# A decode layer on one Trainium2 core: 256 of 1088 tokens leave the dense expert dots and use fetched rows of a turned weight table

## The chip, the cores and the metric

The kernel is one launch on one core of a Trainium2 chip. The metric is the device time of that launch in microseconds (us), lower is better. Engines are named as in the profile: PE is TensorE (PEld its weight loads), DVE is VectorE, ACT is ScalarE, POOL is GpSimd, SP is SyncE, which only issues DMAs here.

## The reference, cut to what matters

One layer for 1024 prompt tokens and 64 sample tokens (T = 1088), d_model 1024: a token mixer (attention beside an SSD scan, merged and projected out), then PEER, a lookup among 16384 one-neuron experts, then a final norm. The change concerns PEER:

```python
qh = (xb @ peer_w_query).reshape(-1, 8, 2, 128)
s1 = einsum('thd,kd->thk', qh[:, :, 0], keys1); s2 = ...         # 128 keys each
v1, i1 = top_k(s1, 16); v2, i2 = top_k(s2, 16)
vals, flat = top_k(v1[..., :, None] + v2[..., None, :], 16)      # 16 of 256
e = i1[flat // 16] * 128 + i2[flat % 16]
g = softmax(vals)
act = gelu(einsum('thkd,td->thk', peer_u[e], xb))                # 128 rows of u per token
out = einsum('thk,thkd->td', g * act, peer_v[e])
```

## The kernel before, in words

`build` runs phases one behind the other, each a block in which the five engines have programs of their own and meet at semaphores; a barrier ends each block.

- `project_phase`: h @ w_in in 11 turns of four 128-column units (`RING` 4). Matmuls are f16 in three products (high and low parts), 72 per unit (`product`, L394). Per turn DVE finds the largest weight of the next turn (`found`, L700), ACT and DVE split the next weights in two parts (L619, L721; `split`), ACT evicts three banks per unit (L645). Behind the turns PE makes v and dt for 9 token tiles in f32 (L601, L606).
- Beside it runs `Sweep`: POOL loads 64 of the 128 chunks of u (512 KB each, 128 partitions x 1024) into a ring of two, and DVE reduces each to its largest magnitude (L322). A load waits only for DVE's reduction of the chunk two before. PE has nothing to do with it.
- `attend_phase`, `ssd_phase`: not touched by the change.
- `merge_phase`: 16 steps for 8 output chunks. Eight branch steps have 12 matmuls with wa (L1943) and 24 with wb (L1949) in f32, eight mix steps have 24 (L1960). At the end of each step DVE evicts, and then sweeps five more chunks (the other 64 of u and 16 of w_query), whose next loads POOL then issues.
- `query_phase`: queries and key scores in 16 columns of tiles; the scores of all 9 token tiles go to memory.
- `dots_phase`: 128 chunks of u in order. For each, PE multiplies the f16 parts with all 1088 tokens in three splits (384, 384, 320), 72 matmuls (L381, `dot_ps`), ACT applies gelu and stores it, ACT and DVE split chunk n+2. Beside it, for one token tile per 14 chunks (`HALF_TURN`), DVE makes the top-16 choice (`select`, pieces 0 to 12), builds one-hots for 16 tokens at a time (`onehots`), and PE turns them to a dense weight table `w` for 832 tokens (`TD`, L2415). DVE also sweeps v, one chunk of 128 per u chunk (L2699).
- `sums_phase`: for 832 tokens dense sums over `w`, gelu and v (L381, `totals_ps`). For the other 256 tokens POOL fetches, 256 times, one gelu value per partition (L3097) and one row of v per partition (L3104), and DVE adds the row times its coefficient (L3040).
- `final_phase`: the last norm and the stores.

The orders are written out by hand: `due`, `ONEHOT_AT` and the pieces say beside which chunk each step stands, and each engine runs its own queue strictly in order. The one wait of the old sweep is:

```python
def gpsimd(self, pool):
    for n in range(self.count + len(self.also)):
        if n >= self.ring:
            pool.wait_ge(self.swept, n - self.ring + 1)
```

Of the kernel before, what the change touches and what calls it, by code (L numbers as in the profile page):

```python
# [23 lines left out]
ALU = mybir.AluOpType  # L24
ACT = mybir.ActivationFunctionType
AX = mybir.AxisListType
# [39 lines left out]
NROWS = 2 * FULL  # L66
ROW_W = T - TD
# [3 lines left out]
LEAD, TURN, TAIL = 8, 28, 8  # L71
HALF_TURN = TURN // 2
SWEPT = NK // 2

# [9 lines left out]
C_ONE, C_NEG, C_NTRI, C_TRI, C_STRICT, C_ID, C_IOTA, C_BTRI, C_BSTRICT, C_SEQ, C_PAIR, C_TOK, C_SIDE = (  # L84
    0, 128, 256, 384, 512, 640, 768, 896, 960, 1024, 1032, 1096, 1098)
NCONST = 1100
# [42 lines left out]
def constants():  # L129
# [17 lines left out]
    c[:, C_TOK], c[:, C_TOK + 1] = TS + p, np.where(p < TS, TS + P + p, p - TS)  # L147
# [5 lines left out]
def build(nc, a):  # L153

    with ExitStack() as top:
# [6 lines left out]
        def keep(name, shape, dt=F32):  # L162
# [11 lines left out]
            u_tops=keep("u_tops", [P, NK + 2 * EH]),  # L174
            units=keep("units", [P, 8]),
        )
        with nc.sbuf_tensor("dt_tok", [P, TILES + 1, SH], F32) as s["dt_tok"]:
# [16 lines left out]
        a["sc"] = nc.dram_tensor("tmp_sc", (TILES + 1, P, 2 * EH, NK), F32, kind="Internal").ap()  # L194
        a["g"] = nc.dram_tensor("tmp_g", (NK, P, TD), F32, kind="Internal").ap()
        a["g_rows"] = nc.dram_tensor("tmp_g_rows", (NK, P, ROW_W), F32, kind="Internal").ap()
        s["row_v"], s["row_g"] = keep("row_v", [P, NROWS], U32), keep("row_g", [P, NROWS], U32)
        s["row_gate"] = keep("row_gate", [P, NROWS])
# [93 lines left out]
class Sweep:  # L292

    STEP = 8

    def __init__(self, nc, ctx, sem, name, a, s, first, count, ring, spare, step=STEP, also=()):
        self.a, self.s, self.first, self.count, self.ring = a, s, first, count, ring
        self.step, self.also = step, also  # L300
        fresh = ring - len(spare)
        own = ctx.enter_context(nc.sbuf_tensor(name + "_sweep", [P, fresh, KC * P], F32)) if fresh else None
        self.buf = spare + [own[:, r, :] for r in range(fresh)]
# [3 lines left out]
    def gpsimd(self, pool):  # L307
        for n in range(self.count + len(self.also)):
            if n >= self.ring:
                pool.wait_ge(self.swept, n - self.ring + 1)  # L310
            src = self.a["u"][self.first + n] if n < self.count else self.a["w_query"][self.also[n - self.count]]
            pool.dma_start(self.buf[n % self.ring], src.rearrange("p k e -> p (k e)")).then_inc(self.loaded[n % self.ring], 16)  # L312

    def vector(self, dve, turn, k):

        r = k % self.ring
        dve.wait_ge(self.loaded[r], turn * (16 * self.step // self.ring) + 16 * (k // self.ring + 1))
# [2921 lines left out]
```

## Time and profile before

| what | value |
| --- | --- |
| median of 3 runs | 4723.21 us (4721.45 to 4727.89) |
| span of the profiled execution | 4720.1 us |
| PE busy | 4462.5 us, 95% of the span |
| DVE / ACT / POOL busy | 2881.6 / 1338.1 / 913.8 us |
| mean granted TensorE clock | 0.965 of full speed |
| DMA | 859.52 MB, mean 182 GB/s |

The profile gives no time of the profiled execution beyond its span, from the first to the last instruction; the median of the runs lies 3.1 us above that span. The span is read by stages, each a stretch in which one block runs. In a row of a table by stretches the columns are: the stretch, its length, busy time of PE, PEld, DVE, ACT and POOL with instruction counts, the mean granted clock (1.00 is 2.4 GHz, 0.50 is 1.2 GHz), the DMA engines' busy share and GB/s.

### The profile page before, as it was taken

How to read it: one execution, taken by the hardware profiler on the slowest of the kernel's cores; microseconds unless marked ns; L12 is line 12 of the kernel's file. 1: busy time of each engine (PE TensorE's matmuls, PEld its weight loads, DVE VectorE, ACT ScalarE, POOL GpSimd, SP SyncE). 2: the span in 40 equal slices, each digit the busy share in tenths (PEclk: the TensorE clock that was granted, in tenths of full speed). 3: DMA queues.
4: the chain of work that ended last, by engine and by line, in shares of the span. 5: the costliest groups of instructions: out<-in, count | busy, mean ns of one | idle time of the engine just before them, and what ended most of it. 6: DMA issues, size and time to landing. Idle time of an engine off the chain costs nothing. (4 is left out here: it accounts for less than half of the span.)

```text
span 4720.1 us, 71047 instructions
## 1 busy us (share of the span) xinstructions
PE 4462.5 (95%) x26288; PEld 2684.0 (57%) x26288; DVE 2881.6 (61%) x5144; ACT 1338.1 (28%) x1823; POOL 913.8 (19%) x982
## 2 busy tenths in 40 slices
PE   6999988999888997999999999999996999999997
PEld 2666643444555665666666666666663555555554
DVE  4456413444865454256667666665536888888885
ACT  3223213333211003224444444443222222222221
POOL 0000103322000110000000000000005656666650
PEclk8999989999978998999999999999998999999998
DMA  4543523331545562245554555555438888888881
GB/s 184 177 149 128 181 58 94 85 86 45 162 137 207 204 212 89 77 148 180 189 192 171 201 191 183 182 200 182 151 119 308 301 297 293 300 293 299 291 289 48
DMA packets 398289, 859.52 MB, mean 182 GB/s; under 512 B 42626, under 2 KB 233730, under 8 KB 389186
## 3 DMA queue, kind: packets, MB, share of 16 engines
q1 hardware_dynamic: 274786, 474.82, 30.1%
q0 software_dynamic: 78752, 283.31, 17.7%
q10 hardware_dynamic: 44480, 97.93, 5.5%
q8 instruction: 151, 2.47, 0.2%
q14 instruction: 120, 0.98, 0.1%
HBM read 677.90 MB, written 178.03 MB: 181 GB/s over the span
## 5 line engine op out<-in xcount | busy, mean ns | idle before, releaser
L381 PE MATMUL dot_ps<-h_parts,u_parts 128*128 128x384 f16 (+1 forms) x9216 | 1454.0, 317 | 7.9 <-PEq L2050 5.4
L381 PEld LDWEIGHTS dot_ps<-h_parts,u_parts 128*128 128x128 f16 x9216 | 893.1, 98 | 499.6 <-issue 8.6
L381 PE MATMUL totals_ps<-act_parts,v_parts 128*128 128x416 f16 x6144 | 1085.1, 340 | 36.8 <-DVE act_parts L3010 28.8
L381 PEld LDWEIGHTS totals_ps<-act_parts,v_parts 128*128 128x128 f16 x6144 | 602.1, 98 | 518.5 <-issue 33.4
L394 PE MATMUL in_ps<-h_parts_in,in_parts 128*128 128x384 f16 (+1 forms) x3168 | 493.0, 318 | 4.7 <-DVE in_parts L721 4.5
L2686 DVE SCALAR_TENSOR_TENSOR u_parts<-u_chunks,units,u_parts 128x1024 f16<-128x1024 f32 x126 | 161.8, 1284 | 517.6 <-ACT u_parts L2470 517.6
L2479 ACT ACTIVATE gelu<-dot_ps,units 128x384 f32<-128x384 f32 (+1 forms) x384 | 216.3, 564 | 804.1 <-PE dot_ps L381 803.6
L394 PEld LDWEIGHTS in_ps<-h_parts_in,in_parts 128*128 128x128 f16 x3168 | 309.4, 98 | 182.3 <-DVE in_parts L721 4.6
L3097 POOL DMA_INDIRECT row_value<-tmp_g_rows,row_g x256 | 305.2, 1192 | 394.0 <-POOLq L2344 316.2
L2945 ACT ACTIVATE v_parts<-v_group,units 128x1024 f16<-128x1024 f32 x128 | 136.9, 1138 | 772.7 <-PE totals_ps L381 740.1
L3104 POOL DMA_INDIRECT rows_in<-in_v,row_v x204 | 285.8, 1401 | 229.9 <-DVE row_sums L3040 98.5
L3021 DVE SCALAR_TENSOR_TENSOR h<-totals_ps,sum_unit,h 128x416 f32<-128x416 f32 x388 | 247.3, 647 | 135.0 <-PE totals_ps L381 134.3
L2399 POOL DMA_DIRECT2D tmp_w<-h x26 | 13.9, 534 | 1471.1 <-ACT h L2507 1471.1
L2507 ACT ACTIVATE h<-w_ps 128x512 f32<-128x512 f32 x208 | 219.5, 1055 | 0.0
L1243 DVE TENSOR_SCALAR soft<-z_ps,bias_v 128x128 f32<-128x128 f32 (+2 forms) x96 | 59.1, 616 | 216.6 <-PE z_ps L1103 215.3
L2470 ACT ACTIVATE u_parts<-u_chunks,units 128x1024 f16<-128x1024 f32 x126 | 144.5, 1147 | 130.4 <-issue 75.9
L978 POOL DMA_DIRECT2D vp<-in_cache_v x256 | 137.5, 537 | 179.9 <-issue 179.9
L381 PE MATMUL query_ps<-h_parts,wq_parts 128*128 128x384 f16 (+1 forms) x1008 | 157.1, 317 | 2.3 <-issue 2.3
L3004 DVE SCALAR_TENSOR_TENSOR v_parts<-v_group,units,v_parts 128x1024 f16<-128x1024 f32 x128 | 158.5, 1278 | 0.2 <-ACT v_parts L2945 0.2
L2699 DVE TENSOR_REDUCE v_tops<-v_sweep 128x1024 f32 (+1 forms) x128 | 154.2, 1207 | 0.5 <-DVE row_gate L2722 0.4
L312 POOL DMA_DIRECT2D merge_sweep<-in_u x64 | 33.9, 530 | 529.9 <-POOLq L1481 288.0
L2999 DVE TENSOR_TENSOR w_groups<-w_groups,gelu_in 128x832 f32<-128x832 f32 x128 | 125.1, 1017 | 18.0 <-DMA gelu_in<-tmp_g 18.0
(371 smaller groups left out, 5294.2 us busy)
## 6 DMA issues: line engine op xcount, KB each, us to landing
u_chunks<-in_u SPq DMA_DIRECT2D x128, 512.0 KB, 5.6
v_sweep<-in_v SPq DMA_DIRECT2D x128, 512.0 KB, 4.7
v_group<-in_v SPq DMA_DIRECT2D x31, 2048.0 KB, 8.4
tmp_g<-gelu ACTq DMA_DIRECT2D x128, 416.0 KB, 2.7
tmp_w<-h POOLq DMA_DIRECT2D x26, 2048.0 KB, 8.1
w_groups<-tmp_w SPq DMA_DIRECT2D x32, 1664.0 KB, 11.7
gelu_in<-tmp_g SPq DMA_DIRECT2D x31, 1664.0 KB, 8.9
merge_sweep<-in_u POOLq DMA_DIRECT2D x64, 512.0 KB, 7.8
```

The costliest lines, as they stand in the source:

```text
L381: mm = pe.matmul(bank, left(x), right(y), start=first and x == 0 and y == 0, stop=last and x == 1)
L394: mm = pe.matmul(bank(q), left(x), right(y, t0, n), start=first is not None and x == 0 and y == 0, stop=last is not None and x == 1)
L978: pool.dma_start(vp[:, q, j, :], src).then_inc(v_in[part], 16)
L2470: act.activation(u16[:, 0, r, :, :], u[:, r, :, :], ACT.Copy, scale=units[:, U_SCALE:U_SCALE + 1]).then_inc(u_hi, 1)
L2479: act.activation(gl[:, r, t0:t0 + n], ps[:, q, 0:n], ACT.Gelu_apprx_tanh, scale=units[:, DOT_UNIT:DOT_UNIT + 1]).then_inc(gelu_done, 1)
L2507: act.activation(w_stage[:, r, :, k:k + 4].rearrange("p e t -> p t e"), w_ps[:, n % 4, :].rearrange("p (t e) -> p t e", e=NK), ACT.Copy, s ...
L2686: dve.scalar_tensor_tensor(u16[:, 1, r, :, :], u[:, r, :, :], units[:, U_SCALE:U_SCALE + 1], u16[:, 0, r, :, :], ALU.mult, ALU.subtract).t ...
L2699: dve.tensor_reduce(out, swept[:, r, :], AX.X, ALU.max, apply_absolute_value=True).then_inc(v_swept, 1)
L3004: dve.scalar_tensor_tensor(v16[:, r, 1, j, :], v[:, r, j, :], units[:, V_SCALE:V_SCALE + 1], v16[:, r, 0, j, :], ALU.mult, ALU.subtract).t ...
L3021: dve.scalar_tensor_tensor(x, ps[:, bank(at), 0:n], sum_unit[:, :], x, ALU.mult, ALU.add).then_inc(held_taken if held(at) else sum_taken, 1)
L3097: pool.indirect_dma_start(value[:, n:n + 1], None, a["g_rows"].rearrange("e p (t o) -> (e p t) o", o=1), bass.IndirectOffsetOnAxis(s["row_ ...
L3104: pool.indirect_dma_start(row[n % RR], None, a["v"].rearrange("g p j d -> (g p j) d"), bass.IndirectOffsetOnAxis(s["row_v"][:, n:n + 1], a ...
```

## The change

The 256 tokens that already took their v rows by fetching now take their u products that way too.

- While the 128 chunks of u pass for the sweep (64 in `project_phase`, 64 in `merge_phase`), PE now transposes each (8 transposes of 128x128 f32, in two fills of a bank), ACT copies the fills to SBUF and stores the chunk as rows to `tmp_u_rows` (512 KB per chunk).
- The sweep of v (128 chunks) leaves `dots_phase`: 64 chunks go beside the u chunks of `project_phase`, 36 beside its nine v/dt tiles (4 each), 28 into `query_phase` (2 per column from the third on).
- `query_phase` keeps the scores of the two fetched tiles (`BLOCKS` 2) in SBUF and makes their top 16 of 128 there.
- `dots_phase` multiplies 832 tokens only, in two splits of 416: 48 matmuls per chunk in place of 72. POOL fetches 256 times 128 rows of u, and DVE multiplies each with the token's h and sums it (`dot_row`). One tile is chosen per 16 chunks in place of 14. ACT issues the stores of `w` in place of POOL.
- `sums_phase` fetches no gelu values any more.

The core of the diff:

```diff
+class Turned:
+    FILLS = 2
+    def load(self, pool, n, src):
+        if n >= self.sweep.ring:
+            pool.wait_ge(self.turned, (n - self.sweep.ring + 1) * self.FILLS)
+        self.sweep.load(pool, n, src)      # which waits for swept >= n - ring + 1
+    def tensor(self, pe, turn, per, k, fill):
+        at = k * self.FILLS + fill
+        if fill == 0:
+            self.sweep.wait_loaded(pe, turn, per, k)
+        pe.wait_ge(self.taken, turn * (per * self.FILLS) + at + 1)
+        for j in range(4):
+            mm = pe.transpose(bank[:, j * P:(j + 1) * P], src[:, col:col + P], ident)
+        mm.then_inc(self.turned, 1)
+    def scalar(self, act, turn, per, k, fill, first=0):
+        act.wait_ge(self.turned, turn * (per * self.FILLS) + at + 1)
+        act.copy(self.rows[:, slot, fill * 512:(fill + 1) * 512], bank).then_inc(self.taken, 1)
+        if fill == self.FILLS - 1:
+            act.dma_start(to, self.rows[:, slot, :]).then_inc(self.stored[slot], 16)
...
 # project_phase
-                sweep.gpsimd(pool)
+                for n in range(SWEPT):
+                    to_rows.load(pool, n, a["u"][n].rearrange("p k e -> p (k e)"))
+                    v_sweep.load(pool, n, a["v"][n // GRP, :, n % GRP, :])
+                for n in range(V_STEPS, V_STEPS + V_TAIL):
+                    v_sweep.load(pool, n, a["v"][n // GRP, :, n % GRP, :])
...
+                            if swept is not None and k % 2 == 0:
+                                to_rows.tensor(pe, swept, PASS, 2 * u + k // 4, k // 2 % 2)
...
+                        for f in range(2 * Turned.FILLS):
+                            to_rows.scalar(act, swept, PASS, 2 * u + f // 2, f % 2)
...
+                    for k in range(4):
+                        v_sweep.vector(dve, 0, PASS, V_STEPS + t * 4 + k)
...
 # merge_phase
-        EACH = 5
+        PASS = 4
...
+                for n in range(SWEPT):
+                    to_rows.load(pool, n, a["u"][SWEPT + n].rearrange("p k e -> p (k e)"))
+                    if n % PASS == PASS - 1:
+                        query_sweep.load(pool, c, a["w_query"][c].rearrange("p k e -> p (k e)"))
...
+                            turn_fill(i * 2 + u, j)
...
+                                if k in (1, 4) or k == 6 and j < NS - 1:
+                                    turn_fill(i * 2 + (KC + u), 3 * j + (1, 4, 6).index(k))
...
-                        for k in range(EACH):
-                            sweep.vector(dve, i, EACH * u + k)
+                        passing(i * 2 + u)
...
 # dots_phase
-                    for q, (t0, n) in enumerate(SPLITS):
+                    for q, (t0, n) in enumerate(DSPLITS):
...
+                for n in range(NROWS):
+                    if n >= RR:
+                        pool.wait_ge(row_dotted, n - RR + 1)
+                    pool.indirect_dma_start(row[n % RR], None, a["u_rows"]..., row_u[:, n:n + 1])
...
+                def dot_row(n):
+                    dve.wait_ge(row_in[n % RR], 16 * (n // RR + 1))
+                    dve.tensor_tensor_reduce(x, x, h_tok[n // FULL], 1.0, 0.0,
+                                             ALU.mult, ALU.add, row_dot[:, n:n + 1]).then_inc(row_dotted, 1)
...
+        ROWS_TURN = (3, 1, 2, 1, 1, 2, 2, 3, 1, 3, 2, 2, 1, 1, 3, 3)
```

PE's queue in the mix steps of `merge_phase`. Before, the 24 matmuls of a step stand together (`merge_ps` is the accumulator, wb the weights):

```order
L1957 ISA
L1960 MATMUL merge_ps<-h,wb 128x384 x16
L1960 MATMUL merge_ps<-h,wb 128x320 x8
L1957 REGISTER_ALU
L1960 MATMUL merge_ps<-h,wb 128x384 x16
L1960 MATMUL merge_ps<-h,wb 128x320 x8
```

and now the transposes of the passing u chunk (`merge_sweep`) stand between them, from the second matmul on:

```order
L2062 ISA
L2065 MATMUL merge_ps<-h,wb 128x384 x2
L316 ISA
L349 ISA
L354 MATMUL merge_turn_ps<-const,merge_sweep 128x128 x4
L2065 MATMUL merge_ps<-h,wb 128x384 x3
L349 REGISTER_ALU
L354 MATMUL merge_turn_ps<-const,merge_sweep 128x128 x4
L2065 MATMUL merge_ps<-h,wb 128x384 x2
L349 REGISTER_ALU
L354 MATMUL merge_turn_ps<-const,merge_sweep 128x128 x4
```

So PE meets the first chunk of a step two matmuls into it (four in a branch step).

DVE's queue at the end of a branch step of `merge_phase` as it is now (`h` is the merged result, `u_tops` the sweep's output). It differs from before in four chunks of u and one of w_query in place of five of one ring:

```order
L2117 TENSOR_TENSOR h<-h,part 128x320
L316 ISA
L324 ISA
L324 TENSOR_REDUCE u_tops<-merge_sweep 128x1
L324 ISA
L324 TENSOR_REDUCE u_tops<-merge_sweep 128x1
```

The reductions stayed behind the step's last eviction (L2117), while PE's use of the same buffers moved into the step.

DVE's queue at the end of a turn of `project_phase`. Before (`in_parts` are the split weights, `rstd` and `proj_sweep` the ring of u), two chunks of u stood behind each split:

```order
L725 REGISTER_ALU
L721 SCALAR_TENSOR_TENSOR in_parts<-in_ring,scales_in,in_parts 128x1024
L317 REGISTER_ALU
L322 ISA
L322 TENSOR_REDUCE u_tops<-rstd 128x1
L322 ISA
L322 TENSOR_REDUCE u_tops<-proj_sweep 128x1
```

and now (`proj_v_sweep` is the ring of v):

```order
L801 REGISTER_ALU
L797 SCALAR_TENSOR_TENSOR in_parts<-in_ring,scales_in,in_parts 128x1024
L324 ISA
L324 TENSOR_REDUCE u_tops<-proj_sweep 128x1
L801 REGISTER_ALU
L797 SCALAR_TENSOR_TENSOR in_parts<-in_ring,scales_in,in_parts 128x1024
L324 REGISTER_ALU
L324 TENSOR_REDUCE v_tops<-proj_v_sweep 128x1
L324 REGISTER_ALU
L324 TENSOR_REDUCE v_tops<-proj_v_sweep 128x1
```

Behind the turn's last split now stand two chunks of v; six of the turn's eight chunks of u, which all stood among the four splits, moved ahead of them.

## Rows read from the trace of the kernel before

**Rows 1.** The page's first line.

```profile
span 4720.1 us, 71047 instructions
```

**Rows 2.** Busy time by stage; columns as named under the table above.

```profile
92.00:591.00 499.00, 495.72 (x3196) 313.10 (x3197) 261.01 (x346) 138.63 (x219) 32.87 (x62) 0.99 0.45 156
591.00:678.00 87.00, 77.63 (x292) 42.09 (x290) 1.65 (x10) 6.86 (x13) 0.10 (x1) 0.96 0.10 34
1451.00:1640.00 189.00, 177.76 (x578) 110.10 (x576) 93.21 (x119) 1.35 (x3) 18.55 (x35) 0.97 0.51 193
1803.00:2030.00 227.00, 219.42 (x1395) 150.82 (x1395) 63.24 (x90) 54.68 (x88) 0.00 (x0) 0.99 0.27 87
2031.00:3550.00 1519.00, 1516.53 (x10904) 999.77 (x10902) 944.78 (x2442) 588.97 (x759) 13.88 (x26) 1.00 0.52 177
```

**Rows 3.** Groups by line: count | busy us, mean ns of one | idle before, releaser.

```profile
L381 PE MATMUL dot_ps<-h_parts,u_parts 128*128 128x384 f16 (+1 forms) x9216 | 1454.0, 317 | 7.9 <-PEq L2050 5.4 <-ACT gelu L2479 2.5
L2566 DVE FIND_INDEX8 top_i<-top,sc_tile 128x8 uint32<-128x128 f32 x144 | 41.1, 285 | 0.0
L2699 DVE TENSOR_REDUCE v_tops<-v_sweep 128x1024 f32 (+1 forms) x128 | 154.2, 1207 | 0.5 <-DVE row_gate L2722 0.4
L3040 DVE SCALAR_TENSOR_TENSOR row_sums<-rows_in,row_coef,row_sums 128x1024 f32<-128x1024 f32 x102 | 130.2, 1277 | 1.5 <-DVE row_sums L3040 0.5
```

**Rows 4.** PE in the sums: four transposes between dense matmuls (start us, duration us).

```profile
4650.17 0.60 PE L2916 MATMUL totals_ps<-const,h 128*128 128x128 f32 x4
4650.61 4.38 PE L381 MATMUL totals_ps<-act_parts,v_parts 128*128 128x416 f16 x24
4654.83 0.60 PE L2916 MATMUL totals_ps<-const,h 128*128 128x128 f32 x4
```

**Rows 5.** Timeline of the merge, end of the first branch step.

```profile
1486.50 7.48 PE L1943 MATMUL merge_ps<-o_all,wa 128*128 128x384 f32 x24
...
1488.03 5.72 DVE L322 TENSOR_REDUCE u_tops<-merge_sweep 128x1024 f32 x5
...
1489.54 0.53 POOL L312 DMA_DIRECT2D merge_sweep<-in_u  x1 [54.14 <-DVE u_tops L322]
```

**Rows 6.** Timeline of the merge, end of the first mix step.

```profile
1657.20 1.53 DVE L1856 SCALAR_TENSOR_TENSOR x_again<-merge_ps,mod,x_again 128x384 f32 x3 [9.88 <-PE merge_ps L1960]
...
1659.37 4.60 DVE L322 TENSOR_REDUCE u_tops<-merge_sweep 128x1024 f32 x4
1660.88 0.53 POOL L312 DMA_DIRECT2D merge_sweep<-in_u  x1 [12.73 <-DVE u_tops L322]
```

**Rows 7.** Loads of merge_sweep, issue to landing: branch steps, then mix steps.

```profile
DMA to landing us min/median/max: 5.3/9.1/10.1
```

```profile
DMA to landing us min/median/max: 3.7/5.4/6.1
```

**Rows 8.** Busy time around PE's long idle in the merge.

```profile
1463.00:1467.00 4.00, 0.00 (x0) 0.00 (x0) 3.96 (x3) 0.00 (x0) 0.00 (x0) 0.53 0.47 200
...
1470.00:1472.00 2.00, 1.91 (x3) 1.18 (x4) 0.04 (x1) 0.00 (x0) 0.00 (x0) 0.50 0.03 8
1472.00:1474.00 2.00, 2.00 (x5) 1.08 (x4) 0.00 (x0) 0.00 (x0) 0.00 (x0) 0.62 0.00 0
```

**Rows 9.** Project: ACT evicts and splits; DVE's last split and its next search.

```profile
140.14 1.47 ACT L645 ACTIVATE stage<-in_ps,unit_in 128x384 f32<-128x384 f32 x3 [6.31 <-PE in_ps L394]
...
142.04 1.15 ACT L619 ACTIVATE in_parts<-in_ring,scales_in 128x1024 f16<-128x1024 f32 x1 [0.43 <-ACT stage L645]
```

```profile
197.06 1.28 DVE L721 SCALAR_TENSOR_TENSOR in_parts<-in_ring,scales_in,in_parts 128x1024 f16<-128x1024 f32 x1
...
203.40 4.42 DVE L700 TENSOR_REDUCE tops_in<-in_ring 128x1 f32<-128x4096 f32 x1 [0.73 <-DMA in_ring<-in_w_in]
```

**Rows 10.** DMA issues by line: count, KB each, median us to landing.

```profile
proj_sweep<-in_u POOLq DMA_DIRECT2D x32, 512.0 KB, 4.6
...
rows_in<-in_v,row_v POOLq DMA_INDIRECT x204, 6.7
```

More of the change, by code:

```diff
@@ L292, with __init__ @@
 class Sweep:
[L296 to L300, printed above, removed]
+    def __init__(self, nc, ctx, sem, name, tops, ring, spare=()):
+        self.tops, self.ring = tops, ring
         fresh = ring - len(spare)
         own = ctx.enter_context(nc.sbuf_tensor(name + "_sweep", [P, fresh, KC * P], F32)) if fresh else None
-        self.buf = spare + [own[:, r, :] for r in range(fresh)]
+        self.buf = list(spare) + [own[:, r, :] for r in range(fresh)]
@@ L314, in vector @@
-    def vector(self, dve, turn, k):
-        r = k % self.ring
-        dve.wait_ge(self.loaded[r], turn * (16 * self.step // self.ring) + 16 * (k // self.ring + 1))
-        dve.sem_inc(self.passed, 1)
-        n = turn * self.step + (self.first + k)
-        out = self.s["u_tops"][:, n:n + 1] if isinstance(n, int) else self.s["u_tops"][:, bass.ds(n, 1)]
-        dve.tensor_reduce(out, self.buf[r], AX.X, ALU.max, apply_absolute_value=True).then_inc(self.swept, 1)
+    def load(self, pool, n, src):
+        if n >= self.ring:
+            pool.wait_ge(self.swept, n - self.ring + 1)
+        pool.dma_start(self.buf[n % self.ring], src).then_inc(self.loaded[n % self.ring], 16)
@@ new lines, in wait_loaded, with vector @@
+    def wait_loaded(self, eng, turn, per, k):
+        eng.wait_ge(self.loaded[k % self.ring], turn * (16 * per // self.ring) + 16 * (k // self.ring + 1))
+    def vector(self, dve, turn, per, k, first=0):
+        self.wait_loaded(dve, turn, per, k)
+        dve.sem_inc(self.passed, 1)
+        n = turn * per + (first + k)
+        out = self.tops[:, n:n + 1] if isinstance(n, int) else self.tops[:, bass.ds(n, 1)]
+        dve.tensor_reduce(out, self.buf[k % self.ring], AX.X, ALU.max, apply_absolute_value=True).then_inc(self.swept, 1)
@@ L569, in _, with turn @@
             def _(pe):
-                def turn(i, last):
+                def turn(i, last, swept=None):
                     for u in range(RING):
@@ L773, in turn @@
                     if swept is not None:
-                        for k in range(2):
-                            sweep.vector(dve, swept, 6 + k)
+                        passing(swept, (), (6, 7))
                     if work:
@@ L1977, in _, with passing @@
                 link = Chain(dve, chain)
+                def passing(step):
+                    for k in range(PASS):
+                        sweep.vector(dve, step, PASS, k, SWEPT)
+                    query_sweep.vector(dve, step, 1, 0, NK)
                 dve.sem_inc(mix_taken, 2)
@@ L2211, in _ @@
                 take(0)
+                rows_top(0)
                 rest_part(WIDE + 1)
@@ L2221, in _ @@
                         rest_part(c + 3)
+                    rows_top(c)
+                    for k in range(V_PASS if c >= WIDE else 0):
+                        v_sweep.vector(dve, 0, 2, (c - WIDE) * V_PASS + k, NK - V_LATE)
 GATE_UP = 4096.0
+LOW = -3.0e38
 A_BITS = 28
```

615 lines of the change are left out of this document (346 added, 269 removed).

## The prediction

> **What bounds the kernel now.** I read the span [rows 1], then the busy time by stage [rows 2], then the groups of instructions [rows 3], then the timelines of the three places that the change touches. In the dots PE is busy 1516.5 of 1519 us at the full clock while DVE is busy 945; PE is the bound, and it waited 7.9 us in all before its dot matmuls [rows 2, 3]. The turns of the input projection (PE 495.7 of 499 us) and the merge (177.8 of 189 in its branch half) are PE-bound too [rows 2]. So work taken from PE in the dots is worth its whole duration, and work or a wait put on PE in the projection or the merge costs its whole duration. DMA moves 156 GB/s in the projection and 193 in the branch half of the merge [rows 2].
>
> **The dots.** Per chunk of u PE streams 3 products x 8 parts x 1088 columns = 26112 columns, and afterwards 19968. The sums have 416-wide matmuls already: 24 of them from 4650.61 to 4654.83 are 4.22 us, 0.176 us each or 0.423 ns a column [rows 4]. 6144 columns less are 2.60 us a chunk, x 128 = **-332 us**. The one-hot matmuls stay (208 groups, as before). At the start PE now transposes h of the 256 tokens, four fills with a wait for ACT's copies: +4.
>
> Can DVE follow? It had 945 us of work; 154 leave with the v sweep [rows 3], and 256 row products come. No row shows such a product with its sum. The nearest is the scaled add of a fetched row, 1.277 us for the same 128x1024 f32 operands [rows 3]; I add 0.07 for the small read of the accumulator that the order has behind each, 1.35 x 256 = 346. DVE then has 1137 us in about 1190: 95% busy, still under PE, but it stands two chunks ahead of PE at most and its heavy chunks come in bunches. I take +16 for PE waits on splits and one-hots (0 to +60). The rows arrive 6.7 us after their issue [rows 10]; a ring of four with 2 to 3 rows per chunk of 8.4 to 9.5 us covers that. Dots in all: **-312 us**.
>
> A page speaks against it. By the Trainium skill, Vector Engine (DVE) Microarchitecture Reference, "Points that are easy to get wrong", an instruction of this family with two non-bf16 SBUF sources runs at half throughput, since no read port is left for the accumulator. The scaled add has two f32 sources and took 1.277 us, so the trace doesn't bear it out without an accumulator, and has no case with one. It is a rival below.
>
> **The transposes.** Each chunk adds two fills of four transposes. Between dense matmuls four transposes took 4650.61 - 4650.17 = 0.44 us [rows 4]. 128 fills in the projection and 128 in the merge: **+56 and +56 us**. The Trainium skill (TensorE: Matmul & The Clock Gate, PE-mode transpose) gives about 275 ns for one in a kernel; 1024 of them one by one would be 282 us in place of 112, but in rows 4 they overlap, so the row decides.
>
> **The merge: a new wait for PE.** DVE still reduces a step's four chunks after the step's last eviction, and only then may POOL load the next step's. Before, nobody but DVE needed those chunks. Now PE needs the first of them near the start of the next step.
> - Branch steps: PE's step ends at 1486.50, DVE starts reducing at 1488.03, POOL issues at 1489.54 [rows 5], and landing takes 5.3 to 10.1, median 9.1 us [rows 7], since wa, wb and gates are loaded at the same moment. The first of a batch is on the short side of it; I take 8.2, so the chunk is there 11.2 us after the step began. PE comes to it after four matmuls (0.31 us each: 24 in 7.48 us, rows 5), 1.25 us. Wait 10 us, in the 7 branch steps after the first: 70.
> - Mix steps: DVE's eviction starts at 1657.20, POOL issues at 1660.88 [rows 6], landing 3.7 to 6.1 [rows 7], 4.6 for the first: 8.3 us, less two matmuls (0.6): 7.7. Seven steps: 54. The first mix step starts later for other reasons, I take 5.
>
> The later chunks of a step follow at intervals of 1.1 us, as DVE's reductions do, while PE's fills are 1 to 1.7 us apart and two make a chunk, so only the first is waited for. Waits: **+129 us** (100 to 160).
>
> The clock: in the merge's one long idle PE's granted clock was 0.53 of full speed from the fourth us on, that is at the lower of its two levels, and still 0.50 in the first 2 us of work after it and 0.62 in the next 2 [rows 8]; that stretch lost 1.0 + 0.8 = 1.8 us. Each of the 15 waits is longer than four us. At 1.7 us each: **+25 us** (0 to 30). Merge in all: 56 + 129 + 25 = **+210**.
>
> **The projection.** ACT's copies (0.59 us) and POOL's extra issues fit between; what does not fit is order. Let E be the end of PE's turn. ACT's eviction starts about E - 0.2, its last split 1.9 later, for 1.15 [rows 9]; DVE's last split ends at E + 4.1, the reduction of v behind it at E + 5.3. POOL's queue has that v buffer's load ahead of the load of chunk 1 of u, which is issued at E + 6.1 and lands 4.6 later [rows 10], E + 10.7. PE wants chunk 1 at E + 7.8 (half a unit and two fills). Then chunk 2: DVE's search of the next weights starts 6.3 us after that last split began and takes 4.42 [rows 9], so chunk 0 is reduced at E + 14.8, chunk 2 lands at E + 19.7, PE wants it at E + 14.2. The two waits together are 5.5 us. A swept turn now moves 17 MB in some 59 us, 286 GB/s where it was 156, so I lengthen the landings by 2 us: 7.5 a turn in six turns, 3 each in the first and last, and 1.3 in seven turns where three splits on ACT (3 x 1.15) hold back the copy that frees the only bank: **+60 us** (30 to 90).
>
> Beside the nine v/dt tiles DVE now reduces four chunks of v each. A slot's cycle is one reduction 1.21, 0.3 to the issue, 4.6 to land [rows 3, 10]: 6.1 us per two chunks, 12.2 per tile, where PE needs 77.6/9 = 8.6 [rows 2]. The tiles end after 8.6 + 8.6 + 8 x 12.2 = 115 us in place of a stage of 87 [rows 2]: +28; with shorter landings, as nothing else loads, **+24** (10 to 35). Projection in all: 56 + 60 + 24 = **+140**.
>
> **The rest.** In the query phase DVE gets 28 reductions (34 us) and 160 searches of 128 scores (0.285 each, rows 3, 46 us) on top of 63 of 227 us [rows 2]; PE covers that but for the last column's, **+3**. The sums lose 256 small fetches; PE is the bound there, 0.
>
> **Sum.** -312 + 140 + 210 + 3 = +41. 4720.1 + 41 = 4761, and the median stands 3.1 us above the profiled span: **4764 us**. 0.2% of this kernel, 9.4 us, is about what a measurement can tell from no change.
>
> **The rivals.**
> 1. *The loads come in time (faster, 0.19).* What decides is the waits of the 15 merge steps. They are 154 us with the clock, 10.3 a step; the forecast turns to no change at 113 us, 7.5 a step, and to faster by 0.2% below 6.9. For it: landings of 3.7 and 5.3 us exist [rows 7], and a stalled merge leaves DMA idle. Against it: the chain of eviction, reduction and issue alone is 3 to 3.9 us and no row lands below 3.7. Waits of half the size give 4764 - 77 = 4687, none give 4610.
> 2. *Half-rate row products (slower, 0.08).* At twice 1.277 a row DVE has 945 - 154 + 654 = 1445 us in the dots and becomes the bound: about +240, 5004. This is the page's rule above; for it only that the accumulating form is not in the trace, against it the 1.277 us.
> 3. *DVE bunches or DMA saturates (slower, 0.07).* Row fetches and copies queue behind 280 GB/s traffic and DVE at 95% makes PE wait each tile: the upper bounds of the dots (+44) and of the projection (+41), 4850.
>
> The change does what it says: the order shows the 48 matmuls per chunk.
>
> **How the numbers follow.** The forecast's own case has 0.66, and its bounds, added as independent, are 50 us either way: 4714 to 4814. It holds 0.04 of faster and 0.08 of no change. With rival 1: faster 0.23, same 0.08, slower 0.69. The range takes in the upper half of rival 1 and rival 3: 4650 to 4850; left out are rival 2 and the deep half of rival 1.
>
> **What would show it.** The dots stage about 1207 us, PE still over 95% busy in it, row products near 1.3 us. In the merge 15 idles of PE of 7 to 11 us, ended by the DMA into merge_sweep or its transposes, with clock below 1.00, and a branch half of some 300 us in place of 189 [rows 2]. In the projection a swept turn near 59 us in place of 499/11 = 45 [rows 2], and DVE the last in the v/dt tiles. I am wrong if the merge grows by less than 150 us, or if the dots are above 1260.

## The result, and the profile after

| | before | after |
|---|---|---|
| median | 4723.68 us | 4779.32 us |
| span of the profiled execution (its time) | 4720.1 us | 4776.6 us (4778.28) |
| mean granted clock | 0.965 | 0.941 |
| runs | 4 (4721.45 to 4727.89) | 4 (4778.28 to 4787.4) |

The ratio is 1.0123, with a 95% interval of 1.0109 to 1.0137: **slower by 56 us**. The forecast was 4764 us, slower. Every time below is a median of all executions; one of query_and_dots_ends took 6392 us at a granted clock of 0.66 and is left out of that kernel's ratio, and its other three have a median of 4778.3 us.

The page of the kernel after, its first line and the engines' busy time:

```profile
span 4776.6 us, 67755 instructions
...
PE 4308.1 (90%) x24256; PEld 2523.7 (53%) x24256; DVE 3174.2 (66%) x5611; ACT 1413.8 (30%) x1943; POOL 1015.5 (21%) x1084
```

Its busy time by stage, the windows laid as in [rows 2] (turns of the projection, v/dt tiles, branch half of the merge, query, dots); columns as there:

```profile
92.00:726.00 634.00, 570.51 (x3709) 379.12 (x3710) 337.61 (x410) 219.42 (x353) 66.27 (x126) 0.95 0.66 228
726.00:844.00 118.00, 82.91 (x291) 43.53 (x289) 44.58 (x45) 6.74 (x12) 17.97 (x34) 0.85 0.58 181
1619.00:1909.00 290.00, 222.51 (x832) 143.24 (x832) 94.31 (x122) 38.86 (x67) 18.48 (x35) 0.88 0.47 183
2172.00:2408.00 236.00, 222.10 (x1407) 153.12 (x1407) 136.49 (x377) 52.77 (x74) 13.75 (x26) 0.97 0.43 138
2409.00:3601.00 1192.00, 1181.66 (x7831) 699.42 (x7830) 1046.67 (x2549) 510.21 (x632) 333.45 (x256) 1.00 0.72 263
```

The dots give 327 us back. The turns cost 135 more, the branch half 101 more, and where the granted clock was 0.97 in the branch half and 0.99 in the turns [rows 2] it is now 0.88 and 0.95, as it was lower behind the merge's idle of PE in [rows 8]. PE's waits for chunks and copies, by the view of waits of the kernel after (us in total, times, longest; `merge_sweep` and `proj_sweep` or `rstd` are ring buffers of u, `merge_rows` and `proj_rows` ACT's copies):

```profile
PE merge_turn_ps L354 <- DMA merge_sweep<-in_u: 109.0, 15, 8.8
...
PE v_ps L354 <- DMA proj_sweep<-in_u: 35.9, 6, 6.5
PE v_ps L354 <- ACT proj_rows L362: 18.9, 10, 10.9
PE v_ps L354 <- DMA rstd<-in_u: 7.8, 3, 5.7
```

One of the 15 in the merge, in the timeline of a step's end; it answers to [rows 5]:

```profile
1655.88 2.74 PE L2043 MATMUL merge_ps<-o_all,wa 128*128 128x384 f32 x8
...
1657.41 4.59 DVE L324 TENSOR_REDUCE u_tops<-merge_sweep 128x1024 f32 x4
...
1659.18 0.53 POOL L312 DMA_DIRECT2D merge_sweep<-in_u  x1 [56.38 <-DVE u_tops L324]
...
1666.49 1.11 PE L354 MATMUL merge_turn_ps<-const,merge_sweep 128*128 128x128 f32 x4 [7.87 <-DMA merge_sweep<-in_u]
1667.39 4.70 PE L2043 MATMUL merge_ps<-o_all,wa 128*128 128x384 f32 x8
```

PE starts the step at 1655.88; DVE begins to reduce at 1657.41, POOL reloads at 1659.18, and the chunk is there at 1666.49. Behind the wait eight matmuls take 4.70 us where they took 2.74 ahead of it: the granted clock is 0.50 from 1666.4 to 1670.0, the lower of its two levels, and 1.00 from 1672 on. The row products, by line, beside the scaled add of [rows 3]:

```profile
L2874 DVE CUSTOM_DVE_ANT_1 u_rows_in<-u_rows_in,h_parts 128x1024 f32<-128x1024 f32 x192 | 229.4, 1217 | 51.3 <-DMA u_rows_in<-tmp_u_rows,row_u 49.0 <-issue 2.3
```

One is 1.217 us long. Back to back they come closer still, by DVE's timeline late in the dots:

```profile
3543.90 1.22 DVE L2874 CUSTOM_DVE_ANT_1 u_rows_in<-u_rows_in,h_parts 128x1024 f32<-128x1024 f32 x1
3545.05 0.08 DVE L2874 DVE_READ_ACCUMULATOR2_ANT row_dot<- 128x1 f32 x1
3545.05 1.22 DVE L2874 CUSTOM_DVE_ANT_1 u_rows_in<-u_rows_in,h_parts 128x1024 f32<-128x1024 f32 x1
```

The next starts 1.15 us after the one before, with the accumulator's read of 0.08 us beside it.

From the first and last matmul of each stage in the two traces:

| stretch | before | after | change | predicted |
|---|---|---|---|---|
| turns of the projection | 499.0 | 633.3 | +134.3 | +116 |
| end of turns to attention's first product | 91.5 | 123.0 | +31.5 | +24 |
| merge, first branch to last mix matmul | 307.4 | 506.9 | +199.5 | +210 |
| query, start to the dots' first matmul | 227.1 | 236.7 | +9.6 | +3, and +4 put to the dots |
| dots | 1519.1 | 1192.3 | -326.8 | -316 |
| last dot to first sum | 29.1 | 43.0 | +13.9 | 0 |
| sums | 1093.8 | 1083.9 | -9.9 | 0 |

The stretches between them add 4; in all +56.

### The profile page after: what moved, and what is told of

Its sections match the earlier page's. It is cut to its first block and busy times, and to the rows that moved or that the text cites. A ratio compares the mean times of both kernels' runs of the same rounds, so it can differ in the third digit from the quotient of the medians.

```text
span 4776.6 us, 67755 instructions
## 1 busy us (share of the span) xinstructions
PE 4308.1 (90%) x24256; PEld 2523.7 (53%) x24256; DVE 3174.2 (66%) x5611; ACT 1413.8 (30%) x1943; POOL 1015.5 (21%) x1084
## 5 line engine op out<-in xcount | busy, mean ns | idle before, releaser
L437 PE MATMUL dot_ps<-h_parts,u_parts 128*128 128x416 f16 x6144 | 1114.0, 340 | 6.9 <-issue 6.9
L437 PEld LDWEIGHTS dot_ps<-h_parts,u_parts 128*128 128x128 f16 x6144 | 594.0, 98 | 459.6 <-issue 11.0
L2532 POOL DMA_INDIRECT u_rows_in<-tmp_u_rows,row_u x192 | 248.5, 1294 | 582.7 <-DVE row_dot L2874 554.8
L2634 ACT ACTIVATE gelu<-dot_ps,units 128x416 f32<-128x416 f32 x256 | 155.6, 608 | 629.3 <-PE dot_ps L437 597.9
L2874 DVE CUSTOM_DVE_ANT_1 u_rows_in<-u_rows_in,h_parts 128x1024 f32<-128x1024 f32 x192 | 229.4, 1217 | 51.3 <-DMA u_rows_in<-tmp_u_rows,row_u 49.0
L3198 DVE SCALAR_TENSOR_TENSOR h<-rows_in,row_coef,h 128x1024 f32<-128x1024 f32 x204 | 260.1, 1275 | 1.4
L362 ACT COPY merge_rows<-merge_turn_ps 128x512 f32<-128x512 f32 x128 | 75.0, 586 | 424.7 <-PE merge_turn_ps L354 424.7
L354 PE MATMUL merge_turn_ps<-const,merge_sweep 128*128 128x128 f32 x512 | 84.7, 292 | 112.5 <-DMA merge_sweep<-in_u 109.0
L324 DVE TENSOR_REDUCE v_tops<-proj_v_sweep 128x1 f32<-128x1024 f32 (+1 forms) x100 | 121.0, 1216 | 90.5 <-DMA proj_v_sweep<-in_v 90.3
L362 ACT COPY proj_rows<-v_ps 128x512 f32<-128x512 f32 x128 | 74.8, 584 | 288.1 <-PE v_ps L354 284.3
```

Source lines behind the costliest of these rows:

```text
L362: act.copy(self.rows[:, slot, fill * 512:(fill + 1) * 512], self.banks[at % len(self.banks)]).then_inc(self.taken, 1)
L437: mm = pe.matmul(bank, left(x), right(y), start=first and x == 0 and y == 0, stop=last and x == 1)
L2532: pool.indirect_dma_start(row[n % RR], None, a["u_rows"].rearrange("n p d -> (n p) d"), bass.IndirectOffsetOnAxis(s["row_u"][:, n:n + 1], ...
L2634: act.activation(gl[:, r, t0:t0 + n], ps[:, q, 0:n], ACT.Gelu_apprx_tanh, scale=units[:, DOT_UNIT:DOT_UNIT + 1]).then_inc(gelu_done, 1)
L2874: dve.tensor_tensor_reduce(x.rearrange("p (k d) -> p k d", d=P), x.rearrange("p (k d) -> p k d", d=P), h_tok[n // FULL], 1.0, 0.0, ALU.mul ...
L3198: dve.scalar_tensor_tensor(to, x, s["row_coef"][:, n:n + 1], to, ALU.mult, ALU.add).then_inc(row_added, 1)
```

## The experiments

Each starts from the change, and its effect is read from the change's 4779.3 us. The ratios are to the kernel before, measured beside each kernel; it took 4722.0 to 4725.6 us there, so differences of 3 or 4 us between kernels of different groups are not read.

### The merge: where the reductions stand

```diff
 with dve.Fori(0, KC // 2) as i:
     for u in range(2):
+        passing(i * 2 + u)
         dve.wait_ge(br_in[u], (i + 1) * 64)
...
-        passing(i * 2 + u)
```

and the same in the mix steps (merge_sweep_first).

> DVE reduces a merge step's four chunks of u and the query chunk ahead of its wait for the step's first product, no longer behind the last eviction. Nothing else moves. Theory (PE waits for loads that are issued late, since DVE frees the buffers late): the 15 waits for the DMA into merge_sweep (109 us) fall below 20 us, the granted clock in the merge returns to 1.00, the merge shrinks from 546 us to 400-430 and the kernel to 4640-4670 us. Rival (the merge is short of DMA: loads, weights, gates and the stored rows, over 6 MB a branch step): landings grow in place of the waits, the merge stays above 480 us and the kernel above 4710.

Measured: **4635.69 us, ratio 0.9815** (0.9799 to 0.9832). That is 144 us under the change and 86 under the kernel before, and 4 us below the range expected. The merge went from 506.9 to 361.9 us. Its two halves, windows of merge_sweep_first:

```profile
1622.00:1839.00 217.00, 208.74 (x832) 136.33 (x832) 99.07 (x127) 38.87 (x67) 21.13 (x40) 0.98 0.75 251
1839.00:1984.00 145.00, 144.84 (x639) 97.86 (x640) 59.24 (x75) 37.52 (x64) 18.50 (x35) 1.00 0.85 273
```

and the groups by line, the fills of the merge:

```profile
L354 PE MATMUL merge_turn_ps<-const,merge_sweep 128*128 128x128 f32 x512 | 77.1, 273 | 2.4 <-ACTq L372 2.4
```

No wait for a landing is left; what remains ahead of the fills is 2.4 us. In the timeline the reloads now stand inside the step, released by PE's own transposes:

```profile
1682.80 0.53 POOL L312 DMA_DIRECT2D merge_sweep<-in_u  x1 [5.08 <-PE merge_turn_ps L354]
...
1684.49 2.74 PE L2043 MATMUL merge_ps<-o_all,wa 128*128 128x384 f32 x8
```

The clock is back at 0.98 and 1.00. The change's mix half had, by its windows:

```profile
1909.00:2126.00 217.00, 164.45 (x639) 107.23 (x640) 58.60 (x75) 37.51 (x64) 21.12 (x40) 0.87 0.53 189
```

DMA now moves 251 and 273 GB/s where the change's halves had 183 and 189, so the rival falls: the chip had the bandwidth, the loads were issued late. Of the 145 us, 111 are idles that PE no longer has in the merge, 109.0 of them the 15 waits. The other 34 agree with the slow clock behind each of the 15: at the one shown above it cost 1.96 us in eight matmuls and 0.51 in four transposes, which times 15 is an estimate of 37.

### The merge without its transposes

```diff
-            to_rows.load(pool, n, ...)
+            sweep.load(pool, n, ...)
...
-                            turn_fill(i * 2 + u, j)
...
+        act.wait_ge(sweep.swept, i * PASS + (k + 1))
+        act.dma_start(a["u_rows"][...], to_rows.rows[:, k % 2, :])
```

> The merge neither transposes nor copies its 64 chunks; it still loads and reduces them, DVE at the step's end as in the change, and ACT still stores 64 blocks of 512 KB into the rows in memory, of a constant. The products of u rows with tokens are wrong for the second half of the chunks. Theory (the merge's growth is PE's fills and what PE waits for, not traffic): the merge falls back from 546 us to 346-360 (before: 345.7), the kernel to 4580-4600 us. Rival (the stored rows cost by themselves, through memory traffic): the merge stays above 400 us, the kernel above 4635.

Measured: 4601.91 us, ratio 0.9745 (0.9729 to 0.9762), for a kernel that leaves out the transposes and the copies of the merge's 64 chunks and stores constants in their place. The merge's last matmuls in its trace, first and last start in it:

```profile
L2060 PE MATMUL merge_ps<-h,wb x384: 432/486/585, 1810.6 to 1927.4; 128*128 128x384 f32 x128, 128*128 128x320 f32 x64
L2043 PE MATMUL merge_ps<-o_all,wa x192: 432/486/585, 1620.1 to 1793.7; 128*128 128x384 f32 x128, 128*128 128x320 f32 x64
```

and the window of its mix half:

```profile
1810.00:1927.00 117.00, 116.44 (x382) 72.63 (x383) 59.17 (x76) 0.00 (x0) 21.10 (x40) 1.00 0.95 339
```

1620.1 to 1927.4 is 307.3 us, the 307.4 of before to a tenth, although DVE still reduces at the step's end and 32 MB are still stored. So the stores cost the merge nothing, and the late reductions cost nothing as long as PE doesn't use the chunks. The kernel ends 2 us above the upper expected value. From the last mix matmul to the query's first it takes 60 us in place of 46, since my edit put ACT's last stores in front of its part of the norm: PE waits 18.7 us for ACT there where it waited 3.5. With merge_sweep_first this parts the merge's +199.5: 54.6 for the fills (361.9 - 307.3), 145 for the waits and what they do to the clock.

### The projection: two waits, one behind the other

```diff
                     set_unit(i)
+                    if swept is not None:
+                        passing(swept, (0,), (0,))
                     found(i + 1)
...
-                        passing(swept, (6,), ())
+                        passing(swept, (6,), (6,))
...
-                        passing(swept, (7,), ())
+                        passing(swept, (7,), (7,))
...
-                    if swept is not None:
-                        passing(swept, (), (6, 7))
```

> In a swept turn of the projection DVE reduces chunk 0 (of u and v) ahead of its search of the next weights, and v's chunks 6 and 7 right behind u's, between the splits, so that no load of u stands behind a late load of v in POOL's queue. Theory (the one wait a turn, 6.4 us at chunk 1 with the slow clock behind it, comes from that queue): the 43.7 us of PE waits for landings of u in the turns fall below 10, the turns shrink from 633 us to 575-590 and the kernel to 4720-4737 us. Rival (the landings are late because DMA moves 250-270 GB/s there): waits of a similar sum come at other chunks, the kernel stays above 4760.

Measured: **4733.24 us, ratio 1.0023** (1.0013 to 1.0032), 46 us under the change. The turns take 581.8 us. In the kernel after, one long wait a turn stood at chunk 1:

```profile
172.37 1.11 PE L354 MATMUL v_ps<-const,proj_sweep 128*128 128x128 f32 x4 [6.30 <-DMA proj_sweep<-in_u]
173.27 4.42 PE L450 MATMUL in_ps<-h_parts_in,in_parts 128*128 128x384 f16 x18
177.53 0.60 PE L354 MATMUL v_ps<-const,proj_sweep 128*128 128x128 f32 x4
177.96 2.93 PE L450 MATMUL in_ps<-h_parts_in,in_parts 128*128 128x384 f16 x18
```

The 18 matmuls behind it take 4.42 us in place of 2.93, the transposes 0.5 longer: a wait of 6.30 costs 8.3. In project_order PE's waits for landings of u in the turns are 4.7 us in 5 pieces, the longest 1.6, where the change had 43.7 in 9. The forecast had a second wait, at chunk 2, and the trace of the change has none. Was it never there, or hidden? Half of the edit alone tells: v's chunks 6 and 7 early, chunk 0 still behind the search.

> One half of project_order alone: v's chunks 6 and 7 are reduced right behind u's, between the splits; chunk 0 is still reduced behind DVE's search of the next weights. The prediction had two waits a turn: at chunk 1 (its load stands behind the late v load in POOL's queue) and at chunk 2 (chunk 0's buffer is held until the search has ended). In the change only the first showed. Theory (the first wait hides the second): chunk 1's wait of 6.4 us goes, chunk 2's comes with 2-5 us, PE's waits for landings of u in the turns are 15-35 us in all, the kernel 4745-4760 us. Rival (the second wait isn't there): below 10 us, the kernel with project_order's 4733 within 5 us.

Measured: 4785.68 us, ratio 1.0124 (1.0108 to 1.0139), no gain at all; its turns take 631.1 us against 633.3. Its timeline:

```profile
179.96 1.11 PE L354 MATMUL v_ps<-const,rstd 128*128 128x128 f32 x4 [5.97 <-DMA rstd<-in_u]
...
242.14 1.11 PE L354 MATMUL v_ps<-const,rstd 128*128 128x128 f32 x4 [7.17 <-DMA rstd<-in_u]
```

The waits moved from proj_sweep's slot (chunk 1) to rstd's (chunk 2) and kept their size: 41.3 us in 8, where the change had 43.7 in 9. The theory holds in kind, and my 15 to 35 us were too low: the first wait had covered the whole second. This half alone is worth 2 us of the turns, both halves together 51. The other half alone (chunk 0 ahead of the search) was not run; that it would do as little, since chunk 1's load would still stand behind the late v load, is argued and not shown.

### The v/dt tiles: two buffers or four

```diff
+        tail_sweep = Sweep(nc, ctx, sem, "proj_tail", s["v_tops"], 4, v_sweep.buf + sweep.buf)
...
-                        v_sweep.vector(dve, 0, PASS, V_STEPS + t * 4 + k)
+                        tail_sweep.vector(dve, 0, 4, t * 4 + k, V_STEPS)
```

> Beside the nine v/dt tiles v's chunks go round four buffers (v's two and u's two, which are free by then) in place of two. DVE's 36 reductions stay. Theory (DVE waits for the landing of a chunk that could not be issued before, two slots for a 4.2-8.4 us landing): the time from the last turn to the attention's start falls from 118 us to 86-95, the kernel to 4747-4757 us. Rival (DMA carries the 18 MB no faster, or the tiles wait for DVE's order): 110 us or more, the kernel within 8 us of 4779.

Measured: 4748.89 us, ratio 1.0061 (1.0044 to 1.0078), 30 us under the change; 93.0 us from the last turn to attention in place of 123.0. The change's DVE in the tiles, then the same with four buffers:

```profile
761.30 1.22 DVE L324 TENSOR_REDUCE v_tops<-proj_v_sweep 128x1 f32<-128x1024 f32 x1 [1.84 <-DMA proj_v_sweep<-in_v]
...
764.00 1.22 DVE L324 TENSOR_REDUCE v_tops<-proj_v_sweep 128x1 f32<-128x1024 f32 x1 [1.48 <-DMA proj_v_sweep<-in_v]
...
767.00 1.22 DVE L324 TENSOR_REDUCE v_tops<-proj_v_sweep 128x1 f32<-128x1024 f32 x1 [1.78 <-DMA proj_v_sweep<-in_v]
```

```profile
762.12 0.17 DVE L913 TENSOR_TENSOR dt_tok<-dt_ps,par 128x16 f32<-128x16 f32 x1 [3.93 <-PE dt_ps L684]
762.24 2.34 DVE L324 TENSOR_REDUCE v_tops<-proj_v_sweep 128x1 f32<-128x1024 f32 x2
...
764.51 1.21 DVE L324 TENSOR_REDUCE v_tops<-rstd 128x1 f32<-128x1024 f32 x1
```

With two buffers each reduction waits 1.5 to 1.8 us for its chunk, and PE waits for DVE's sum of dt behind it; with four DVE waits for PE.

### The ends of the query phase and of the dots

Dealing of the row products, and the v chunks of the last columns reduced before their scores:

```diff
+                    for k in range(...):
+                        v_sweep.vector(dve, 0, 2, k, NK - V_LATE)
                     take(c)
...
                     rows_top(c)
-                    for k in range(V_PASS if c >= WIDE else 0):
-                        v_sweep.vector(dve, 0, 2, (c - WIDE) * V_PASS + k, NK - V_LATE)
...
-        ROWS_TAIL = (4, 3, 3, 3, 4, 3, 4, 4)
+        ROWS_TAIL = (4, 4, 4, 4, 4, 4, 3, 1)
```

> Two ends of stages on DVE. In the query phase the v chunks of a column are reduced ahead of the wait for its scores, and the last column's with the one before; in the dots' last eight chunks the products of rows are dealt 4, 4, 4, 4, 4, 4, 3, 1 in place of 4, 3, 3, 3, 4, 3, 4, 4. Theory (both stages end when DVE does, 11.5 us after PE at the dots' start and 9 us after PE at their end, the latter since a ring of four rows waits for its last fetches): PE's idle ahead of the dots falls by 3-5 us, the gap from the last dot to the first sum from 43 us to 35-38, the kernel falls by 6-12 us to 4767-4773. Rival (the block ends and the first loads set both gaps): less than 3 us in all.

Measured: 4780.92 us, ratio 1.0122 (1.0103 to 1.0141): no gain that can be told. PE's idle ahead of the dots fell by 2.9 us, a little less than expected, and the gap to the sums from 43.0 to 37.1, as said. The dots took 1199.1 us in place of 1192.3, which proves nothing: project_v_order_only, whose dots are those of the change, took 1199.6. But PE's wait before the last one-hots grew from 1.95 (first line, the change) to 4.79 us (second line):

```profile
3585.09 1.08 PE L2559 MATMUL w_ps<-right,left 128*128 128x128 f16 x16 [1.95 <-issue]
```

```profile
3587.16 1.86 PE L2560 MATMUL w_ps<-right,left 128*128 128x128 f16 x16 [4.79 <-issue]
3588.82 5.82 PE L437 MATMUL dot_ps<-h_parts,u_parts 128*128 128x416 f16 x24
```

The one-hots stand on DVE behind row products that wait for rows of a ring of four, by DVE's timeline of query_and_dots_ends shortly before:

```profile
3575.58 1.23 DVE L2875 CUSTOM_DVE_ANT_1 rstd<-rstd,h_parts 128x1024 f32<-128x1024 f32 x1 [6.14 <-DMA rstd<-tmp_u_rows,row_u]
```

So I took twelve rows out of the last chunks and gave them to the turns:

```diff
-        ROWS_TURN = (3, 1, 2, 1, 1, 2, 2, 3, 1, 3, 2, 2, 1, 1, 3, 3)
-        ROWS_TAIL = (4, 3, 3, 3, 4, 3, 4, 4)
+        ROWS_TURN = (3, 1, 2, 1, 1, 2, 2, 3, 1, 3, 2, 2, 1, 1, 4, 4)
+        ROWS_TAIL = (3, 2, 2, 2, 2, 2, 2, 1)
```

> The change with the products of rows dealt otherwise in the dots alone: 33 a dense turn in place of 31 (4, 4 at its end in place of 3, 3), and 16 in the last eight chunks in place of 28 (3, 2, 2, 2, 2, 2, 2, 1). Theory (the end of the dots is late because DVE has 28 rows left for the last eight chunks and a ring of four, and the last one-hots stand behind them): PE's wait ahead of the last one-hots (2.0 us in the change, 4.8 in query_and_dots_ends) goes, the gap from the last dot to the first sum falls from 43 us to 36-38, the kernel by 5-9 us to 4770-4774. Rival (DVE in the turns, 89% busy, has no room for two more): the dots grow by more than 8 us and the kernel is not faster.

Measured: 4797.21 us, ratio 1.0156 (1.0142 to 1.0170), 18 us above the change. The gap fell to 37.1 us, as the theory had it, and the wait before the last one-hots didn't go (2.6 us); but the dots grew to 1210.8 us. The view of waits of this kernel:

```profile
PE w_ps L2559 <- DVE right L2857: 16.1, 9, 3.1
```

In the change this wait was 1.5 us, once. What the rival foretold came: dots longer by more than 8 us, no gain. Its reason, that DVE has no room for two more products a turn, is not shown. DVE's busy time in the dots hardly rose (1050 us for 1047); what rose is its waiting for fetched rows, from 51.8 to 69.4 us. Ahead of the one-hots for which PE waited 2.57 us at 2790.87, DVE stood still for rows:

```profile
2780.75 1.22 DVE L2874 CUSTOM_DVE_ANT_1 rstd<-rstd,h_parts 128x1024 f32<-128x1024 f32 x1 [4.54 <-DMA rstd<-tmp_u_rows,row_u]
...
2783.64 1.22 DVE L2874 CUSTOM_DVE_ANT_1 u_rows_in<-u_rows_in,h_parts 128x1024 f32<-128x1024 f32 x1 [1.66 <-DMA u_rows_in<-tmp_u_rows,row_u]
```

Ahead of the 3.12 us at 3118.16 it worked without a pause from 3093 on, after three waits for rows of 7.4 us together within ten. So late rows have a part in these waits; how much is theirs and how much is the two products' own time, no run parts.

### All moves together

five_moves is merge_sweep_first, project_order, tail_ring_of_four and query_and_dots_ends in one.

> The change with all moves of order together: merge reductions first, the projection's order, the tail's ring of four, the query's and the dots' ends. Nothing is left out. Theory (the losses stand in different stages and add): 4779.3 - 143.6 - 46.1 - 30.4 - (6 to 12) = 4547 to 4553 us, and the whole stays under the kernel before by 3.6%. Rival (what one stage gives up returns elsewhere, for instance as DMA traffic of 290 GB/s or as late DVE work): 4575 us or more.

Measured: **4550.91 us, ratio 0.9633** (0.9619 to 0.9646). The losses add nearly as if they were independent: 4779.3 - 143.6 - 46.1 - 30.4 = 4559, and 8 less. The expected value took these 8 from the ends, and there it was lucky: by stage the query phase gave 2.9 us and the gap to the sums 5.6, but the dots took 9.2 more than the change's. The turns gave 53.4, the v/dt tiles 29.9 and the merge 144.6, 227.9 us together, where the totals of the single runs have 220.1; equal dots scatter by as much as this differs.

six_moves lets ACT make its splits one by one:

```diff
+                            if u == 3 and f < 3 and not last:
+                                if f == 0:
+                                    act.wait_ge(scales.ready, i + 2)
+                                split(i, f)
                             to_rows.scalar(act, swept, PASS, 2 * u + f // 2, f % 2)
```

> five_moves, and in the projection ACT makes its three splits of a turn's next weights one by one ahead of the fourth unit's copies of rows, no longer in one piece behind the third unit. Theory (PE's 19 us of waits for ACT's copy, 10 of them, come from the 3.45 us piece in front of the only bank): all but the first of these waits (11 us) go, 6-8 us less than five_moves. Rival (the splits come late for DVE and the next turn's first product): as much or more is lost again, and the two are within 3 us or the other way round.

Measured: 4548.03 us, ratio 0.9631 (0.9618 to 0.9645). PE's waits for ACT's copy fell from 19.5 us in 12 to 13.9 in 3, but its waits for landings rose from 4.4 us to 9.4, and the two kernels can't be told apart. What is left of the waits for ACT is one of 10.9 us, at the first swept turn after the convolution: ACT had waited for DVE's convolution just before, 7.1 and 6.7 us in the change's timeline.

six_moves_rows_in_turns is six_moves with the dealing of rows_into_turns.

> six_moves with the dots' end by rows_into_turns in place of the 4, 4, 4, 4, 4, 4, 3, 1. Theory (the two ends of the dots are independent of the rest): dots 1192 us in place of 1201, the kernel 5-10 us under six_moves' 4548.0: 4538-4543. Rival (the dots' 1201 us come from faster chunks of the stages before, or scatter): within 3 us of six_moves.

Measured: 4562.26 us, ratio 0.9657 (0.9644 to 0.9670), 14 above six_moves, with dots of 1217.3 us: the same loss as in rows_into_turns, and the expectation, written before that one's result was known, falls with it.

six_moves_old_rows is six_moves with the change's dealing, and with a second edit, to ACT's copies in the projection's first turn.

> six_moves with the products of rows dealt as in the change (4, 3, 3, 3, 4, 3, 4, 4), and ACT taking the first three fills of the projection's first turn between its splits of h instead of behind them (PE waited 2.5 us there). Theory (six_moves' dots of 1201 us are long since its dealing put row products with late rows ahead of the last one-hots): dots 1190-1195 us, the gap to the sums back at 43 us, the kernel 3-8 us under six_moves' 4548.0. Rival (the 1201 are scatter or come from the shifted stages before): dots at 1200, the kernel 0-5 us above six_moves.

Measured: 4550.88 us, ratio 0.9639 (0.9625 to 0.9652). The dots are 1192.6 us again, for 1201.4 in six_moves, and the gap 44.3 for 37.1. That the dealing sets the gap stands in every run (37.1 to 37.4 with fewer rows at the end, 42.0 to 44.3 otherwise). For the dots it is less sure: 1201.4 lies only 2 us outside the range that equal dots cover. Together the two stretches are 1.6 us shorter, and the kernel is not faster: the turns, where the second edit stands, take 583.1 us for 577.4, with one wait for a landing of 6.8 us in the first turn, where six_moves has one of 1.1. So this run doesn't price the dealing alone. Neither dealing made the kernel faster. A larger ring of rows would be the next thing; it wasn't tried.

## Why the prediction was right, and where its terms were off

**Sign and size.** Forecast 4764, measured 4779.3. The large terms came by the mechanism stated: PE's columns in the dots, its transposes, and its waits for chunks that are loaded late. Two parts were wrong, the turns' second wait and the ends of stages, and the 15 us that the total is off are what is left when errors of both signs cancel: the dots gave 11 more than said and the merge cost 11 less, the turns cost 18 more, the tiles 8, the start of the sums 14 less 10 in the sums themselves. That the total is so near is in part luck. The signs named beforehand came in the main: 15 waits in the merge, though the mix steps' were under 7 us, a branch half of 290 us for 300, a swept turn of 61.5 for 59 (172.37 to 233.83), dots of 1192 for 1207. The bounds too were summed too small: by the terms' own ranges they are 53 us down and 63 up, not 50; nothing hangs on it here.

**The dots** gave 326.8 us, against 332 in columns less 16 for waits of PE. The waits were taken too large: PE idled 6.9 us ahead of dot matmuls and 3.5 ahead of one-hots. DVE was busy 1047 of 1192 us, 88%, not 95. A row product with its read takes 1.19 us by DVE's busy time, not 1.35, which is 41 of the 90 us between 1137 and 1047; the rest of DVE's work was less than I had summed. The step behind the 16 us was sound in kind: in rows_into_turns twelve products moved bring PE 16.1 us of waits for one-hots, in part through rows that come late.

**The half-rate rival** is out: 1.217 us for the accumulating form is below the 1.277 of the scaled add [rows 3]. By the Trainium skill, Vector Engine (DVE) Microarchitecture Reference, "Points that are easy to get wrong", two sources in SBUF that are not bf16 halve the rate of the form S2S2D2_STT, since no port is left for the accumulator. The row product runs here as a custom instruction with a read of the accumulator behind it, and for it the trace doesn't bear the rule out; no run has the scaled add itself with an accumulator.

**The transposes.** Forecast 56 us in the merge, measured 54.6 between the two merge runs: 0.43 us for four.

**The merge's waits.** Forecast 129 + 25 for the clock, measured 145 in all, 109 of it idle: 8.1 us in each of seven branch steps where I had 10, and 52.5 in the eight mix steps where I had 59. For the branch steps I had 3 us of chain, 8.2 of landing, and four matmuls (1.25 us) ahead of the fill. In the step shown the chain is 3.3 (1655.88 to 1659.18), the landing 7.3, and eight matmuls stand ahead, 2.74 us: the miscount of these is the largest part. The trace records each f32 product of the kernel as two matmuls (24 for a step's 12 with wa), so my 0.31 us was half a product; the mix steps have the same slip. The clock's share was taken too low, 1.7 us a wait where the one shown cost 2.5, and the two errors nearly cancel. That only the first chunk of a step is waited for was right: 15 waits for chunks, no more. Rival 1 needed waits below 6.9 a step with the clock; they were 9.7.

**The projection's turns** (+134.3 against 116) hold a step that failed. I had two waits a turn, 7.5 us together; there was one, of about 6, which hid the other. ACT's wait of 10.9 us behind the convolution was not foreseen, and the 1.3 a turn that I gave to ACT's splits measured mostly 0.5 to 0.8. So the idle came out at 62.6 us (35.9 + 18.9 + 7.8) against my 60, from other parts. What I left out is the clock behind it, though I charged it in the merge: eight long waits (six into proj_sweep, one of 5.7 us into rstd, ACT's) at about 2 us, as at the one of 6.30, are by that estimate 16 of the 18 us that I was short. The traffic by which I lengthened the landings was 254 GB/s in the first swept turns (92 to 240 us), not 286.

**The v/dt tiles** (+31.5 against 24): the mechanism as stated, DVE's cycle 11.7 us a tile by the sums of dt in its timeline, where I took 12.2 and then shortened it for quieter DMA. It should have stood as worked out, +28; some 3 us more are not explained.

**The ends.** Not foreseen at all: +13.9 between dots and sums. Some 6 us is DVE behind its last rows (both dealings take it out); the rest goes with a stall that moved: before, PE started its sums sooner and then waited 8.0 us for DVE, which it no longer does, and that is most of the sums' -9.9. The kernel before, its sums by line:

```profile
L381 PE MATMUL totals_ps<-act_parts,v_parts 128*128 128x416 f16 x6144 | 1085.1, 340 | 36.8 <-DVE act_parts L3010 28.8 <-DVE h L3021 8.0
```

The two are to be read as one, +4. In the query phase 3.4 of the 9.6 us are the tokens' transposes, which I had in the dots; the other 6 are DVE, which ends the phase behind PE with the searches and v chunks of the last columns (PE's wait ahead of its next work is 11.5 us for 5.4), where I had 3.

## What to carry to other kernels

When a buffer that only a slack engine read is given to the bound engine as well, the order of the release matters more than the work added: here 55 us of transposes came with 145 us of waits, and moving the release ahead of the engine's own wait took them away with the same traffic. Where two waits may stand one behind the other, curing one may show nothing; test them together before calling either harmless. And charge the slow clock wherever a long idle of PE is charged.

## What the runs showed of the hardware

- An idle of 6.3 us in the projection cost PE 8.3: 18 matmuls behind it took 4.42 us in place of 2.93 and four transposes 1.11 in place of 0.60, at a granted clock of 0.50. In the merge 111 us less idle, 109 of it in 15 pieces, made 145 us less time.
- The accumulating product of two f32 operands of 128x1024 took 1.217 us and started every 1.15 us back to back, with its accumulator's read of 0.08 beside it; the scaled add of the same size without a sum took 1.277. No run has this product without its sum.
- DMA had room in the merge: the mix half of the merge moved 189 GB/s in the change, 273 with the loads issued in time, and 339 without the transposes, where the same chunks pass in less time.
- The dots stage of the seven kernels whose dots are the same code took 1190.5 to 1199.6 us; what sets these 9 us stays open.
